# A sample's down projection: from split weights in a stage of its own to raw float32 tiles between row tiles

**Profiler page.** How to read it: one execution, slowest core, us unless ns; L and a number is a source line. 1 busy time by engine, 2 the same in 40 slices (tenths; PEclk the granted TensorE clock), 3 DMA queues, 4 the chain that set the end, 5 groups by cost and what they waited for, 6 DMA issues and landing times.

```text
span 1085.6 us, 19541 instructions
## 1 busy us (share of the span) xinstructions
PE 1033.4 (95%) x7160; PEld 948.9 (87%) x7160; DVE 638.5 (59%) x947; ACT 396.3 (37%) x771; POOL 388.0 (36%) x445
## 2 busy tenths in 40 slices
PE   5999999999999799999999999999997999999697
PEld 4999998888886699999999999999996777877485
DVE  5376547655544767657657656666747326552654
ACT  5412244444322433333333333333324423431551
POOL 2011100000001348658658668667653002020245
PEclk9999999999999799999999999999998999999899
DMA  8311332002224335454454464364356846642844
GB/s 274 97 32 41 94 67 60 21 1 85 91 98 121 90 92 158 128 163 142 130 174 136 121 190 136 115 188 144 107 165 250 294 164 213 206 138 92 306 140 160
DMA packets 171778, 147.19 MB, mean 136 GB/s; under 512 B 22096, under 2 KB 143504, under 8 KB 171728
## 3 DMA queue, kind: packets, MB, share of 16 engines
q1 hardware_dynamic: 171728, 146.51, 43.2%
HBM read 105.52 MB, written 41.06 MB: 135 GB/s over the span
## 4 chain that ended last, share of the span: by engine, by line
PE 89%; DVE 5%; DMA 3%; ACT 1%; issue 1%; SPq 0%; POOL 0%; POOLq 0%; ACTq 0%; DVEq 0%
PE ps L1004 27%; PE ps L1005 27%; PE ps L1006 27%; DMA xd_in<-act_scratch 2%; PE ps L1041 1%; DVE w_dn L1749 1%; DVE x_dn L1749 1%; DMA wd_in<-t_scratch 1%; PE ps L1176 1%; PE ps L1154 1%; PE ps L1106 1%; PE ps L1339 1%; PE ps L1340 1%; PE ps L1138 1%; DVE x_forms L1749 1%
## 5 line engine op out<-in xcount | busy, mean ns | idle before, releaser
L1004 PE MATMUL ps<-x_forms,w_forms 128*128 128x256 f32 (+1 forms) x1232 | 354.6, 288 | 9.9 <-DVE w_forms L1749 6.8
L1005 PE MATMUL ps<-x_forms,w_forms 128*128 128x256 f32 (+1 forms) x1232 | 355.3, 288 | 0.0
L1006 PE MATMUL ps<-x_forms,w_forms 128*128 128x256 f32 (+1 forms) x1232 | 354.1, 287 | 0.0
L1004 PEld LDWEIGHTS ps<-x_forms,w_forms 128*128 128x128 f32 x1232 | 236.8, 192 | 10.7 <-issue 6.1
L1006 PEld LDWEIGHTS ps<-x_forms,w_forms 128*128 128x128 f32 x1232 | 236.4, 192 | 0.0
L1005 PEld LDWEIGHTS ps<-x_forms,w_forms 128*128 128x128 f32 x1232 | 236.2, 192 | 0.0
L1004 PE MATMUL ps<-w_dn,x_dn 128*128 128x512 f32 x308 | 123.0, 399 | 20.6 <-issue 9.9
L1005 PE MATMUL ps<-w_dn,x_dn 128*128 128x512 f32 x308 | 122.1, 396 | 0.0
L1006 PE MATMUL ps<-w_dn,x_dn 128*128 128x512 f32 x308 | 121.7, 395 | 0.0
L1749 DVE TENSOR_TENSOR w_forms<-w_sums,w_forms 128x512 fp32r<-128x512 f32 x88 | 74.1, 843 | 68.2 <-ACT w_forms L1547 67.7
L1749 DVE TENSOR_TENSOR w_dn<-wd_in,w_dn 128x1024 fp32r<-128x1024 f32 (+1 forms) x48 | 61.1, 1277 | 78.4 <-ACT w_dn L1663 77.8
(11 more groups left out here) (242 smaller groups left out, 2076.9 us busy)
## 6 DMA issues: line engine op xcount, KB each, us to landing
xd_in<-act_scratch SPq DMA_DIRECT2D x35, 512.0 KB, 5.8
t_raw<-in_w_down SPq DMA_DIRECT2D x88, 128.0 KB, 2.6
act_scratch<-act_sums SPq DMA_DIRECT2D x22, 512.0 KB, 3.8
wd_in<-in_w_down SPq DMA_DIRECT2D x20, 512.0 KB, 6.3
wd_in<-t_scratch SPq DMA_DIRECT2D x20, 512.0 KB, 4.7
stage<-in_w_in SPq DMA_DIRECT2D x28, 256.0 KB, 3.6
w_stage_even<-in_w_gate SPq DMA_DIRECT2D x22, 256.0 KB, 3.3
w_stage_even<-in_w_up SPq DMA_DIRECT2D x22, 256.0 KB, 4.5
```

The costliest lines, as they stand in the source:

```text
L1004: mm(out, wh, xh, start=first, stop=False, skip_group_check=onto)
L1005: mm(out, wh, xl, start=False, stop=False, skip_group_check=onto)
L1006: return mm(out, wl, xh, start=False, stop=last, skip_group_check=onto)
```

**Starting point.**

| what | value |
|---|---|
| median of 3 runs | 1086.38 us |
| the profiled execution | 1087.48 us, span 1085.6 us, mean granted clock 0.984 |
| TensorE matmul busy | 1033.4 us, 95% of the span |
| VectorE busy | 638.5 us, 59% |
| ScalarE busy | 396.3 us, 37% |
| DMA moved | 147.19 MB, mean 136 GB/s |
| chain that ended last | TensorE 89%, VectorE 5%, DMA 3% |

**Reference program.**

```python
D_MODEL, SEQ, DEC_SEQ = 1024, 1024, 32
D_FF = 2816

def swiglu(h, w_gate, w_up, w_down):
    return (jax.nn.silu(h @ w_gate) * (h @ w_up)) @ w_down

yp = yp + swiglu(rms_norm(yp, g_ffn[l]), w_gate[l], w_up[l], w_down[l])
ys = ys + swiglu(rms_norm(ys, g_ffn[l]), w_gate[l], w_up[l], w_down[l])
y_prompt = rms_norm(yp, g_final)
y_sample = rms_norm(ys, g_final)
```

**Change tried.** The sixth stage is removed, and with it the split of the sample's activations. The sample's product becomes 44 plain float32 matmuls: `w_down` is loaded once more, raw, as 22 tiles of 512 KB into two slots, on the same SyncE queue, and the matmuls on each tile stand behind certain row tiles of the first, second, fourth and fifth stages. Successive contraction tiles go to the four 32-row quarters of one PSUM bank, which VectorE adds up at the end of each half.

```diff
-STAGES = 8
-STAGE_PRODUCT = [P1, P2, P6, P5, P3, None, P7, P4]
+STAGES = 7
+STAGE_PRODUCT = [P1, P2, P6, P5, P3, P7, P4]
...
-SAMPLE_BANKS = [DOWN_B[0], DOWN_B[3]]
+SAMPLE_BANK = DOWN_B[3]
+QUARTERS = [slice(DEC * x, DEC * x + DEC) for x in range(4)]
+SAMPLE_TURNS = {(0, 1): 2, (0, 3): 2, (1, 0): 2, (1, 1): 2, (1, 2): 2, (1, 3): 1,
+                (3, 0): 2, (3, 2): 2, (4, 0): 2, (4, 1): 2, (4, 2): 2, (4, 3): 1}
+RAW_SLOTS = 2
+
+def raws_before(n, t):
+    return sum(c for at, c in SAMPLE_TURNS.items() if at < (n, t))
...
+        raw = [y_odd[:, 2 * x:2 * x + 2, 0:512] for x in range(RAW_SLOTS)]
...
+            def load_raw(r):
+                h, c = divmod(r, CHUNKS)
+                if r >= RAW_SLOTS:
+                    sp.wait_ge(raw_used, r - RAW_SLOTS + 1)
+                else:
+                    sp.wait_ge(product_done, product_count(last, P4, 0))
+                sp.dma_start(raw[r % RAW_SLOTS], w_down[:, 2 * c:2 * c + 2, 512 * h:512 * h + 512]
+                             ).then_inc(raw_landed[r % RAW_SLOTS], 16)
...
             for n in range(1, STAGES):
-                if n == 6:
-                    for g in range(GROUPS_A_FORM):
-                        load_x(GROUPS_A_FORM * PRODUCT_STAGE.index(n) + g)
                 for g in range(GROUPS_A_FORM):
+                    if g == GROUPS_A_FORM - 1:
+                        for r in range(raws_before(n - 1, 0), raws_before(n, 0)):
+                            load_raw(r)
                     load_w(GROUPS_A_FORM * n + g)
-                    if n not in (5, 6):
-                        load_x(GROUPS_A_FORM * PRODUCT_STAGE.index(n) + g)
+                    load_x(GROUPS_A_FORM * n + g)
...
-            def down_sample(n):
...
+            def down_sample(r):
+                h, c = divmod(r, CHUNKS)
+                if r == 0:
+                    pe.wait_ge(c12_ready, 2 * STEPS)
+                    for x in range(2):
+                        pe.wait_ge(sample_landed[x], 16)
+                if r == CHUNKS:
+                    pe.wait_ge(u2_down, TILES)
+                pe.wait_ge(raw_landed[r % RAW_SLOTS], 16 * (r // RAW_SLOTS + 1))
+                for e in range(2):
+                    last = mm(ps[QUARTERS[(2 * c + e) % 4], SAMPLE_BANK, :], sample_in[e][:, c, :],
+                              raw[r % RAW_SLOTS][:, e, :], start=c < 2, stop=c >= CHUNKS - 2)
+                last.then_inc(raw_used, 1)
 
             for n in range(STAGES):
-                if n == 5:
-                    down_sample(n)
-                    continue
                 for t in range(TILES):
-                    if n in (0, 1, 4) and t == TILES - 1:
-                        down_sample(n)
                     down_tile(n, t)
+                    for r in range(raws_before(n, t), raws_before(n, t + 1)):
+                        down_sample(r)
```

More of the change, by code:

```diff
@@ L44 @@
 BANK_1, BANK_6, BANK_A, BANK_B = [2, 4], [3, 5], [0, 6], [1, 7]
-STAGES = 8
-STAGE_PRODUCT = [P1, P2, P6, P5, P3, None, P7, P4]
-F_B11, F_B21, F_T2, F_T1, F_B22, F_B12, F_T3, F_T4 = range(STAGES)
-PLAIN_OF = {F_B11: (0, 0), F_B21: (1, 0), F_B22: (1, 1), F_B12: (0, 1)}
+STAGES = 7
+STAGE_PRODUCT = [P1, P2, P6, P5, P3, P7, P4]
+F_B11, F_B21, F_T2, F_T1, F_B22, F_T3, F_T4 = range(STAGES)
+PLAIN_OF = {F_B11: (0, 0), F_B21: (1, 0), F_B22: (1, 1)}
 T_OF = {F_T1: 0, F_T2: 1, F_T3: 2, F_T4: 3}
-PRODUCT_STAGE = [0, 1, 2, 3, 4, 6, 7]
-N_FORMS = 7
-A_A11, A_S2, A_S1, A_S4, A_S3, A_A12, A_A22 = range(N_FORMS)
+A_A11, A_S2, A_S1, A_S4, A_S3, A_A12, A_A22 = range(STAGES)
 A_OF = {P1: A_A11, P2: A_A12, P6: A_S2, P5: A_S1, P3: A_S4, P7: A_S3, P4: A_A22}
@@ L332, in build @@
                      place("sample_in_odd", [P, CHUNKS, DEC], h_at + 43008)]
-        sample_act = [place("sample_act_even", [P, CHUNKS, 2, DEC], h_at + 60928, F32R),
-                      place("sample_act_odd", [P, CHUNKS, 2, DEC], h_at + 63744, F32R)]
         y_even = place("y_acc_even", [P, TILES, D], work_at + 40960)
         y_odd = place("y_acc_odd", [P, TILES, D], work_at)
+        raw = [y_odd[:, 2 * x:2 * x + 2, 0:512] for x in range(RAW_SLOTS)]
         y_sample = place("y_acc_sample", [DEC, D], work_at + 57344)
@@ L341, in build @@
         y_scratch = nc.dram_tensor("y_scratch", [TOK, D], F32)
-        act_scratch = nc.dram_tensor("act_scratch", [CHUNKS * N_FORMS, P, 512], F32)
+        act_scratch = nc.dram_tensor("act_scratch", [CHUNKS * STAGES, P, 512], F32)
         t_scratch = nc.dram_tensor("t_scratch", [4 * CHUNKS, P, 512], F32)
@@ L463, in build @@
         sample_landed = [sem(f"sample_landed{x}") for x in range(2)]
-        sample_hi = sem("sample_hi")
-        sample_lo = sem("sample_lo")
+        raw_landed = [sem(f"raw_landed{x}") for x in range(RAW_SLOTS)]
+        raw_used = sem("raw_used")
         sample_back = sem("sample_back")
@@ L474, in build @@
         group_done = sem("group_done")
-        sample_done = sem("sample_done")
         u_copied = sem("u_copied")
@@ L549, in tile_finished @@
             else:
-                eng.wait_ge(tile_done, (TILES - 1) * PRODUCT_STAGE.index(n) + t + 1)
+                eng.wait_ge(tile_done, (TILES - 1) * n + t + 1)
         @block.sync
@@ L559, in _ @@
             act_rows = act_scratch.ap().rearrange("n p t -> p n t")
-            act_pairs = act_scratch.ap().rearrange("(c x) p t -> p x c t", x=N_FORMS)
+            act_pairs = act_scratch.ap().rearrange("(c x) p t -> p x c t", x=STAGES)
             t_rows = t_scratch.ap().rearrange("(x c) p t -> p c x t", x=4)
@@ L696, in store_step @@
                     if q == 0:
-                        sp.dma_start(act_rows[:, bass.ds(N_FORMS * c + A_A11, 1), cols],
+                        sp.dma_start(act_rows[:, bass.ds(STAGES * c + A_A11, 1), cols],
                                      cc[0][:, j, 2:3, 0:2 * P]).then_inc(hidden_out[0][j], 16)
                     else:
-                        sp.dma_start(act_rows[:, bass.ds(N_FORMS * c + A_A12, 2), cols],
+                        sp.dma_start(act_rows[:, bass.ds(STAGES * c + A_A12, 2), cols],
                                      cc[1][:, j, 2:4, 0:2 * P]).then_inc(hidden_out[1][j], 16)
@@ L708, in store_sums @@
                     sp.wait_ge(act_sums_ready, 6 * c + (3 * j + 3))
-                    sp.dma_start(act_rows[:, bass.ds(N_FORMS * c + A_S2, 4), 2 * P * j:2 * P * j + 2 * P],
+                    sp.dma_start(act_rows[:, bass.ds(STAGES * c + A_S2, 4), 2 * P * j:2 * P * j + 2 * P],
                                  act_sum[j][:, :, :]).then_inc(act_sums_out[j], 16)
@@ L781, in load_x @@
                     sp.wait_ge(product_done, product_count(last, [P6, P6, P5][k], 1))
-                form = A_OF[STAGE_PRODUCT[PRODUCT_STAGE[m]]]
+                form = A_OF[STAGE_PRODUCT[m]]
                 dst = xd_in[k % STAGED_FORMS][:, 0:pairs, :]
                 sp.dma_start(dst, act_pairs[:, form, c0:c0 + pairs, :]).then_inc(xd_in_landed[k % STAGED_FORMS], 16)
+            def load_raw(r):
[6 more added lines that the diff above has]
+                             ).then_inc(raw_landed[r % RAW_SLOTS], 16)
             def load_resid(k):
@@ L814, in _ @@
             for n in range(1, STAGES):
-                if n == 6:
-                    for g in range(GROUPS_A_FORM):
-                        load_x(GROUPS_A_FORM * PRODUCT_STAGE.index(n) + g)
                 for g in range(GROUPS_A_FORM):
+                    if g == GROUPS_A_FORM - 1:
+                        for r in range(raws_before(n - 1, 0), raws_before(n, 0)):
+                            load_raw(r)
                     load_w(GROUPS_A_FORM * n + g)
-                    if n not in (5, 6):
-                        load_x(GROUPS_A_FORM * PRODUCT_STAGE.index(n) + g)
-                if n in (4, 6):
+                    load_x(GROUPS_A_FORM * n + g)
+                if n in (4, 5):
                     for k in ((2, 3) if n == 4 else (4, 5)):
@@ L979, in resid_odd @@
                 pool.wait_ge(resid_landed[k % 2], 16 * (k // 2 + 1))
+                pool.wait_ge(raw_used, 2 * CHUNKS)
                 nc.gpsimd.tensor_tensor(y_odd[:, t, 0:512], r[:, 0:512], du[:, t, :], ALU.add).then_inc(c21_begun, 1)
@@ L1281, in down_tile @@
                 p = STAGE_PRODUCT[n]
-                m = PRODUCT_STAGE.index(n)
                 if p == P1:
@@ L1290, in down_tile @@
                 elif p == P6:
-                    if t == 0:
+                    if t == TILES - 1:
                         pe.wait_ge(sample_added, 1)
@@ L1306, in down_tile @@
                 for g, pairs in enumerate(GROUP_PAIRS):
-                    kw, kx = GROUPS_A_FORM * n + g, GROUPS_A_FORM * m + g
+                    kw = kx = GROUPS_A_FORM * n + g
                     if t == 0:
@@ L1319, in down_tile @@
                     last.then_inc(tile_done, 1)
-            def down_sample(n):
[L1323 to L1327, removed]
-                    pe.wait_ge(u2_down, TILES)
[L1329 to L1340, removed]
-                    if n == 5:
```

(43 more changed lines are left out.)

**Predicted.** The prediction took TensorE as the limit in the down projection, every wait of it paid in full. 1086.4 - 32 + 13 + 61 = 1128, a little more if the quarters overlap badly: 1131 us, 1108 to 1158.

**After the run.** Change in run time: +4.4%.

The kernel with the change takes 1133.93 us (median of 4 runs, 1132.67 to 1135.15) against 1086.09 us on the same chip: a ratio of 1.044, with a 95% interval of 1.042 to 1.046. It is 47.8 us slower; the forecast was 1131 us.

The account below looks back on a forecast made before the run.

Parts of the forecast that it names:

- four waits of TensorE for raw tiles: Load queue, down projection: each stage's first raw tiles, issued behind the next stage's fifth group, land late; 52 us of wait.
- Sizes of these waits: Waits before the first sample matmuls: 17 us first stage, 12 us second, about 11.5 us each fourth and fifth.
- What comes behind each wait: TensorE after each wait for raw tiles: 2.3 us of low clock, bringing the 52 us of waits to 61 us.
- the one hole of the kernel before: TensorE's 9.9 us wait behind the sample-only stage, then eleven matmuls at the lower clock costing 2.3 us; taken to go.
- The sample's matmuls: 44 plain float32 matmuls of 512 columns on four 32-row quarters, assumed to run mostly at once: 13 us added.
- What goes: Down projection: 20 us of sample matmuls in four stages, the 9.9 us wait and 2.3 us of low clock; minus 32 us.
- the 3 us on top: Allowance for the four quarters of one bank overlapping badly, lifting the sum of 1128 us to 1131 us.
- later pairs of a stage: Raw tiles after a stage's first pair: claimed to load under a row tile and cost no wait.
- the author's estimate for early first pairs: Forecast for issuing each stage's first pair earlier: the four waits fall under 3 us each, about 1064 us, 1060 to 1075.

**Why the prediction was right.**

**The main cause, as forecast: four waits of TensorE for raw tiles that stand too far back in the queue.** The prediction said that the first raw tiles of each of the four stages with sample matmuls are issued behind the fifth group of the next stage, and that this group is held until the next stage's second group is converted. In the profile after, TensorE waited 19.0, 12.8, 13.9 and 12.5 us for these tiles, 58.2 us together, more than the whole 47.8 us by which the kernel became slower. About 30 us of them passed before the tiles were issued and 28 us between their issue and the first matmul. With the first pair of each stage (the two raw tiles of its first sample matmuls) issued earlier, and nothing else changed, the kernel took 1083.7 us instead of 1133.9, though the same 11.5 MB went over the same queue. With the raw tiles cut to 64 KB in the old order it still took 1128.9 us, and a tile that small was used 6.6 us after its issue, against 6.2 us for one of 512 KB. So it is the place in the queue and not the raw tiles' own bytes. For the part behind the issue, the Trainium skill says in "DMA: Bandwidth & Descriptors", section "Queues, rings and completion order", that on each DMA engine descriptors are consumed in ring order. The small tiles, issued behind four loads of 512 KB and landing no earlier than the large ones, agree.

**What holds the fifth group.** In three of the four stages the conversion waits for the stage's first row tile: in the second and fourth because ScalarE first copies that row tile out, in the fifth because VectorE first adds it up. The largest wait, 19.0 us in the first stage, has another gate: the second stage's activations, loaded behind the last stores, landed only at 853.2, more than 16 us after the first row tile was done at 836.6. The forecast took the issue time of the first stage from the profile before (856.7; 856.0 after), so it had the size without naming this gate.

**Sizes of these waits.** The forecast was 17, 12, 11.5 and 11.5 us, 52 in all; measured were 58.2. The issue time was right to 1 us in the first stage; the landing was put too early. From issue to the first matmul it took 7.7 us in the first stage and 6.2 in the second, where the forecast had about 5.4; four loads of 512 KB issued just ahead were still on their way.

**What comes behind each wait.** The forecast was 2.3 us of low clock a wait, 9 in all, from the one hole of the kernel before. About 11 us were measured, but not all of it is clock. The granted clock was 0.50 in the 4 us after the wait of the second stage, the 1.2 GHz level, and TensorE had done nothing for 12.8 us before. The sample matmuls on the first pair took 3.0 to 3.1 us, where a pair that had landed took 1.0 us at full clock: 8.3 us more over the four. With raw tiles of 64 KB, which landed together, they took 2.0 us at the same granted clock. So about 4 us of the 8.3 are clock, and about 4 us are the second tile of the pair landing 1.2 us behind the first, which the prediction did not have. In three of the four stages the row tile behind starts with three or four matmuls 0.43 us apart instead of 0.23, about 3 us more; in the fifth stage it starts at full clock.

**The sample's matmuls.** The forecast was 13 us, on the assumption, which no row showed, that four 32-row quarters run mostly at once. The assumption was right. The trace shows each float32 matmul as two records; at full clock the four matmuls on two raw tiles are eight records that start four at a time, from 882.79 to 882.82 and again from 883.25. With only two raw tiles, loaded once and early, the 44 matmuls were busy 13.2 us.

**What goes.** The forecast was 32 us: 20 of sample matmuls, 9.9 of the hole behind the sample-only stage, 2.3 of clock. The kernel with only two raw tiles loaded took 1068.5 us where the kernel before took 1085.1, so 16.7 us less with its 13.2 us of sample matmuls in it. It also still waited 2.2 us for the sample's activations, and lost some 2 us around the 12 places where sample matmuls stand between row tiles (about 0.2 us each). Added up that is about 34 us for what goes.

**The sum.** 58.2 us of waits, 20.5 of sample matmuls (four pairs of them long) and 5.3 of slower matmuls around them make 84.0 us; 20.2, 9.9 and 2.3 us are gone, and with them a wait of TensorE of 1.2 us for the sum of the sample's first half, 33.6 in all. That leaves 50.4 us against 47.5 us of span. Of the rest 0.7 us is an earlier start of the first full stage and 0.9 us shorter waits for conversions; 1.3 us stay unexplained. That the forecast of 1131 us came within 3 us is in part luck: its terms gave 1128, the 3 us on top were for quarters that overlap badly, which they did not, and waits 6 us longer than forecast took their place.

**One step of the prediction failed without harm.** It said that later pairs of a stage load under a row tile at no cost. In the change that was so; the likely reason, which no run tests, is that the wait for the first pair had already put TensorE behind the queue. With the first pairs early it was not so: TensorE waited 8.7 us for raw tiles, 5.0 us of them before the second pair of the second stage, which stands behind the same fifth group. With that pair also moved ahead the kernel took 1076.6 us, 0.991 of the kernel before, and that wait was gone. The same oversight is most of why the author's estimate for early first pairs, 1064 us, was 20 us too low: with no raw tile to wait for the kernel took 15 us less.

**What to carry to other kernels.**

In a queue that blocks in program order, a load is issued no earlier than the last wait ahead of it allows: ask of every inserted load which engine must have done what before its turn comes, and compare that with when it is wanted. Here, in three of four stages, a transfer that is wanted after the first row tile was placed behind one that can't be issued until that row tile is done, and a change that took some 34 us of work and waits away brought 58 us of waiting. When the first of several waits is taken away, look for the next load behind the same gate before counting the gain.

**What the runs showed of the hardware that was not expected.**

- Going from two column quarters of TensorE to four was nearly free. The sample matmuls on one raw tile (four records, two quarters) took 0.98 us and those on two raw tiles (eight records, four quarters) 1.00 us. The Trainium skill gives up to 4 times for an operand of 32 columns ("TensorEngine Tiling (Array Packing)", section "Overview"); the trace agrees as far as these two turns go from two quarters to four.
- Two raw tiles of 512 KB loaded one after the other were used 1.2 us apart, and at the lower clock the matmuls on them took 3.1 us. Two of 64 KB were used 0.17 us apart, and the same matmuls at the same granted clock took 2.0 us.
- The change added 8.65 MB to the queue (146.51 to 155.16 MB), and these runs show no price of it in bandwidth: with 1 MB of it moved ahead of a stage's groups, TensorE waited for these groups neither before nor after the move.
